# A decoder layer on eight cores: keys and values projected first, own squares summed by TensorE

### What is the reference?

```python
h = rms_norm(x, g_pre)                      # x: 2048 rows of 1024, float32
proj = einsum('bsd,dc->bsc', h, w_in)       # 3328 columns
rq, rk, rv, rg, aq, ak, av, ag = split(proj)
ret = retention(rq, rk, rv) * silu(rg)      # 4 heads of 128, chunks of 128; all earlier rows enter the state
att = swa_sink_attention(aq, ak, av, sinks) * silu(ag)   # window 128: own rows and the tile before them
out = einsum('bsc,cd->bsd', concatenate([ret, att]), w_out)
x = x + rms_norm(out, g_post)
```

### What was edited?

The order of own units becomes `akav` (tiles 0, 1, 2), `aq`, `ag` and the rest. The third row tile is loaded and split among the first steps. The unturned copies of these three tiles are no longer loaded: VectorE squares the turned tile in place, and TensorE multiplies it by a column of ones, eight plain float32 products for each tile. In the stage of the early tiles the fourth late weight gets a buffer of its own (`late_sb`), loads of rows move in the queue, and squares, row norms and one spread of scales change their places.

```diff
-UNITS = [(b, t) for b in range(len(BLOCKS)) for t in range(B_TILES[b])]
-UNITS.remove((1, 2))
-UNITS.insert(UNITS.index((2, 1)), (1, 2))
+
+AKAV = BLOCKS.index("akav")
+UNITS = [(b, t) for b in [AKAV] + [b for b in range(len(BLOCKS)) if b != AKAV] for t in range(B_TILES[b])]
 OWN_UNITS = len(UNITS)
-BANKED = [u for u in UNITS if u[1] < OWN]
+BANKED = [u for u in UNITS if u[0] != AKAV]
...
+for _piece, _ks in ((("w", 1, 0), (0, 1)), (("x", 0), (0, 1, 2, 3)), (("x", 1), (0, 1, 2, 3)), (("w", 1, 0), (2, 3)),
+                    (("x", 2), (0, 1, 2, 3)), (("w", 1, 1), (4, 5)), (("x", 0), (4, 5, 6, 7)),
+                    (("x", 1), (4, 5, 6, 7)), (("w", 1, 1), (6, 7)), (("x", 2), (4, 5, 6, 7)), (("w", 0, 0), (0,)),
+                    (("w", 0, 0), (1,)), (("w", 0, 1), (2, 3)), (("w", 0, 2), (4, 5)), (("w", 0, 3), (6, 7))):
+    FIRST_STEPS += [(_piece, _ks)] if _piece[0] == "x" else [(_piece, (_k,)) for _k in _ks]
+    EARLY_LOADS.append((_piece, _ks))
+EARLY_LOADS += [("ident", None), (("w", 2, 0), None), (("w", 2, 1), None)]
...
+AKAV_TURNS = [(0, (0, 1)), (1, (0, 1)), (0, (2, 3)), (1, (2, 3)), (2, (0, 1, 2, 3)), (0, (4, 5)), (1, (4, 5)),
+              (0, (6, 7)), (1, (6, 7)), (2, (4, 5, 6, 7))]
...
-PIECES = [("w", 2, 2), ("w", 2, 3), ("x", 2), ("n", 1), ("n", 2)]
+PIECES = [("w", 2, 2), ("w", 2, 3)]
...
-HOME = [(3, 2, 0, 1, 4)[n % HOMES] for n in range(20)] + [3, 2, 0, 4, 1, 2]
+HOME = [(3, 4, 0, 1, 2)[n % HOMES] for n in range(18)] + [1, 2, 4, 0, 1]
...
-        t_k = [kept_pair[:, 0:SEC], kept_pair[:, SEC:DM], kept_late, kept_pair[:, 0:SEC]]
+        t_k = [kept_pair[:, 0:SEC], kept_pair[:, SEC:DM], kept_late, late_sb[:, :]]
...
             def load_t4(j):
-                if j < 3:
-                    sp.wait_ge(t_lo, 2 * HALF_KT)
-                else:
-                    sp.wait_ge(t4_lo, 1)
+                sp.wait_ge(t_lo, 2 * HALF_KT)
                 sp.dma_start(t_k[j], w_k_late[j, :, :]).then_inc(t_k_in[j], 16)
...
             for s in range(PAIRS):
+                if s + 2 < PAIRS:
+                    load_rows(chunk_b(s + 2))
                 if s + 1 < PAIRS:
                     load_b2(s + 1)
                     load_a2(s + 1)
-                if s + 2 < PAIRS:
-                    load_rows(chunk_b(s + 2))
-                    load_a1(s + 2)
                 if s + 3 < PAIRS:
                     load_rows(chunk_a(s + 3))
                 if s + 2 < PAIRS:
+                    load_a1(s + 2)
                     load_b1(s + 2)
...
+            def first_tile(b, t, k):
+                x_step = first_step_of(("x", t), k)
+                w_step = first_step_of(("w", b, k // (KT // W_PIECES[b])), k)
+                rows = prev_part if t == OWN else partial(x_part, t)
+                width = 2 * P if b == AKAV else SEC
+                for xp, wp in passes:
+                    pe.wait_ge(*((first_hi, max(x_step, w_step) + 1) if xp + wp == 0 else
+                                 (first_lo, (w_step if wp else x_step) + 1)))
+                    mm = nc.tensor.matmul(own_bank(b, t)[:, 0:width], rows(xp, k), w_part(b, wp, k),
+                                          start=(k == 0 and xp + wp == 0), stop=(k == KT - 1 and xp == 1))
+                if k == KT - 1:
+                    mm.then_inc(unit_done, 1)
+
+            def norm_sum(n):
+                raw = early_home["x", n]
+                pe.wait_ge(half_made, 2)
+                pe.wait_ge(own_squared, n + 1)
+                for k in range(KT):
+                    mm = nc.tensor.matmul(ps_turn[:, n:n + 1], raw[:, P * k:P * (k + 1)], one, start=(k == 0),
+                                          stop=(k == KT - 1))
+                mm.then_inc(norm_summed, 1)
+
             def first_units():
-                for p in range(W_PIECES[0]):
+                for t, ks in AKAV_TURNS:
+                    for k in ks:
+                        first_tile(AKAV, t, k)
+                for k in range(KT):
                     for t in range(OWN):
-                        for k in (2 * p, 2 * p + 1):
-                            x_step, w_step = first_step_of(("x", t), k), first_step_of(("w", 0, p), k)
-                            for xp, wp in passes:
-                                pe.wait_ge(*((first_hi, max(x_step, w_step) + 1) if xp + wp == 0 else
-                                             (first_lo, (w_step if wp else x_step) + 1)))
-                                mm = nc.tensor.matmul(own_bank(0, t)[:, :], x_part(t, xp, k), w_part(0, wp, k),
-                                                      start=(k == 0 and xp + wp == 0),
-                                                      stop=(k == KT - 1 and xp == 1))
-                        if p == W_PIECES[0] - 1:
-                            mm.then_inc(unit_done, 1)
+                        first_tile(0, t, k)
+                    if k >= KT - 1 - OWN:
+                        norm_sum(k - (KT - 1 - OWN))
...
                     plain_state(1)
-                    spread_rho(1)
                 if s == PAIRS - 1:
                     ret_score(0)
 
                 product(nth_product("P6", s) - 1)
+                if s == 0:
+                    spread_rho(1)
...
             left_high("P7", 0)
+            t4_high(3)
             scale_p1(0)
-            t4_high(3)
             left_high("P1", 1)
+            x_square(8)
...
                 keep_p16(s)
                 left_high("P3", s)
-                if s + 2 < PAIRS:
-                    x_square(chunk_a(s + 2))
...
+                if s + 3 < PAIRS:
+                    x_square(chunk_a(s + 3))
...
             def own_square(n):
-                raw, here = staged(("n", n))
-                dve.wait_ge(*here)
-                nc.vector.scalar_tensor_tensor(out=raw, in0=raw, scalar=1.0, in1=raw, op0=ALU.mult, op1=ALU.mult,
-                                               accum_out=ss[:, n:n + 1]).then_inc(own_squared, 1)
+                raw = early_home["x", n]
+                dve.wait_ge(first_lo, last_step(("x", n)))
+                nc.vector.tensor_tensor(raw, raw, raw, ALU.mult).then_inc(own_squared, 1)
 
             def row_var(n):
-                if n < OWN:
-                    dve.wait_ge(own_squared, n + 1)
-                else:
-                    dve.wait_ge(squared, n - OWN + 1)
-                nc.vector.tensor_scalar(zs[:, n:n + 1], ss[:, n:n + 1], 1.0 / DM, EPS, ALU.mult,
+                if n <= OWN:
+                    dve.wait_ge(norm_summed, OWN + 1)
+                    squares = ps_turn[:, n:n + 1]
+                else:
+                    dve.wait_ge(squared, n - OWN)
+                    squares = ss[:, n:n + 1]
+                nc.vector.tensor_scalar(zs[:, n:n + 1], squares, 1.0 / DM, EPS, ALU.mult,
                                         ALU.add).then_inc(var_ready, 1)
 
...
+            for i, (piece, ks) in enumerate(FIRST_STEPS):
                 first_low(i)
-            w_low(1, 0)
-            w_low(1, 1)
-            own_square(0)
-            row_var(0)
+                if piece[0] == "w" and piece[1] != AKAV and ks[0] in (2, 4, 6):
+                    own_square(ks[0] // 2 - 1)
             w_low(2, 0)
+            for n in range(OWN + 1):
+                row_var(n)
             w_low(2, 1)
+            w_low(2, 2)
             gate_scales(0)
-            w_low(2, 2)
+            gate_scales(1)
             w_low(2, 3)
-            x_low(2)
-            own_square(1)
-            row_var(1)
             keep_turned(0)
-            gate_scales(1)
             w_low(3, 0)
-            row_var(2)
             make_gate("ag", 0)
...
+            row_var(7)
             left_low("P2", 0)
             make_s4(0)
             left_low("P7", 0)
-            for j in range(3):
+            pair_scales(1)
+            t4_make(3)
+            for j in range(HALF_KT):
                 t4_low(j)
-            row_var(7)
-            t4_make(3)
-            pair_scales(1)
-            t4_low(3)
             scale_a(1, 0)
             for s in range(PAIRS):
                 nxt, late = s + 1 < PAIRS, s == PAIRS - 1
...
```

More of the change, by code:

```diff
@@ L135 @@
 HOMES = STAGES + 2
-HOME = [(3, 2, 0, 1, 4)[n % HOMES] for n in range(20)] + [3, 2, 0, 4, 1, 2]
+HOME = [(3, 4, 0, 1, 2)[n % HOMES] for n in range(18)] + [1, 2, 4, 0, 1]
 A_STAGE, B_STAGE, N_STAGE = (HOME[PIECES.index(("n", n))] for n in (5, 3, 4))
-SPLIT = [("w", 1, 0), ("w", 1, 1), ("w", 2, 0), ("w", 2, 1)] + [p for p in PIECES if p[0] != "n"]
+SPLIT = [("w", 2, 0), ("w", 2, 1)] + [p for p in PIECES if p[0] == "w"] + [("x", 3), ("h", 2)]
 OUT_PIECES = [(half, c, kp) for half in ("att", "ret") for c in range(2) for kp in range(2)]
@@ L186, in layer @@
         diag = sb("diag", [P, P])
-        first_act = sb("first_act", [P, 1])
+        late_sb = sb("late_sb", [P, SEC])
         ss = sb("ss", [P, SLOTS])
@@ L200, in layer @@
         rv_s = sb("rv_s", [P, OWN, RET_HEADS])
-        oss = sb("oss", [P, OWN, 2])
-        oz = sb("oz", [P, OWN])
```

(107 more changed lines are left out.)

21 lines of the change are left out of this document (2 added, 19 removed).

### What did one profiled run look like?

One profiled execution on the slowest core, in us unless ns is written; L12 is line 12 of the kernel. 1 busy time (PEld: TensorE's weight loads), 2 busy tenths in 40 slices (PEclk: granted clock), 3 DMA queues, 4 the chain that ended last, 5 costly groups with the idle time before them and its releaser, 6 DMA issues.

```text
span 303.4 us, 4781 instructions; the slowest of 8 cores (295.6 to 303.4 us)
## 1 busy us (share of the span) xinstructions
PE 286.3 (94%) x1411; PEld 237.9 (78%) x1411; DVE 197.1 (65%) x401; ACT 144.5 (48%) x299; POOL 13.9 (5%) x25
## 2 busy tenths in 40 slices
PE   7779999999999996997999999999999999999992
PEld 6559888888888885776888887788888888789881
DVE  1667869789888777456358637747935852827643
ACT  4666699868455252326237236507612634224030
POOL 0000000000001100001001000100100000000100
PEclk9999999999999999597999999999999999999999
DMA  6899979876992604243124114313112104642303
GB/s 149 243 325 322 329 220 327 283 206 192 234 314 98 173 0 127 84 104 105 37 87 154 36 37 132 111 37 104 36 37 77 62 2 143 207 113 76 159 1 137
DMA packets 16152, 42.62 MB, mean 140 GB/s; under 512 B 2048, under 2 KB 3200, under 8 KB 16128
## 3 DMA queue, kind: packets, MB, share of 16 engines
q1 hardware_dynamic: 15984, 42.32, 45.2%
q10 hardware_dynamic: 144, 0.00, 0.0%
HBM read 41.27 MB, written 1.05 MB: 139 GB/s over the span
## 4 chain that ended last, share of the span: by engine, by line
PE 74%; DMA 8%; DVE 5%; issue 5%; ACT 3%; SPq 3%; DVEq 0%; POOLq 0%; ACTq 0%
PE proj L770 35%; PE proj L649 18%; PE proj L874 7%; PE ps_state L709 4%; DMA v_own<-w_akav 3%; SPq L495 3%; PE proj L817 2%; DMA stage<-x_rows 2%; DMA score<-w_k_late 2%; PE ps_pair L649 1%; DMA biased<-w_k_late 1%; PE ps_pair L786 1%; ACT x_sb L1071 1%; PE ps_pair L790 1%; DVE x_sb L1414 1%
## 5 line engine op out<-in xcount | busy, mean ns | idle before, releaser
L770 PE MATMUL proj<-w_sb,x_sb 128*128 128x512 f32 x504 | 125.4, 405 | 2.7 <-ACT tok L1095 2.7
L770 PEld LDWEIGHTS proj<-w_sb,x_sb 128*128 128x128 f32 x504 | 95.9, 194 | 23.3 <-issue 3.5
L649 PE MATMUL proj<-w_sb,x_sb 128*128 128x512 f32 (+1 forms) x384 | 84.8, 379 | 1.4 <-DVE w_sb L1275 1.4
L649 PEld LDWEIGHTS proj<-w_sb,x_sb 128*128 128x128 f32 x384 | 68.3, 188 | 14.6 <-issue 1.8
L1414 DVE TENSOR_TENSOR x_sb<-stage,x_sb 128x512 fp32r<-128x512 f32 x30 | 20.5, 685 | 35.1 <-ACT x_sb L1071 35.0
L1071 ACT CAST x_sb<-stage 128x512 fp32r<-128x512 f32 x30 | 18.5, 623 | 30.7 <-PE proj L770 26.2
L628 POOL TENSOR_TENSOR rs<-zs,minus_half 128x1 f32<-128x1 f32 x16 | 10.4, 653 | 204.1 <-DVE zs L1346 204.1
L988 ACT ACTIVATE stage<-stage 128x1024 f32<-128x1024 f32 x13 | 13.8, 1061 | 7.9 <-DMA stage<-x_rows 7.9
L1090 ACT COPY tok<-proj 128x512 f32<-128x512 f32 x6 | 3.5, 586 | 26.8 <-PE proj L770 26.8
L676 PE MATMUL proj<-w_sb,x_sb 128*128 128x512 f32 x48 | 13.3, 410 | 2.4 <-ACT x_sb L1138 1.8
L1275 DVE SCALAR_TENSOR_TENSOR w_sb<-stage,gain,w_sb 128x512 fp32r<-128x512 f32 x20 | 13.9, 748 | 1.5 <-ACT w_sb L997 1.4
(11 more groups left out here) (171 smaller groups left out, 343.2 us busy)
## 6 DMA issues: line engine op xcount, KB each, us to landing
stage<-x_rows SPq DMA_DIRECT2D x16, 512.0 KB, 5.4
stage<-x_turned SPq DMA_DIRECT2D x24, 256.0 KB, 2.7
stage<-w_blocks SPq DMA_DIRECT2D x10, 512.0 KB, 5.7
kv_sb<-w_blocks SPq DMA_DIRECT2D x8, 512.0 KB, 5.9
stage<-w_out_att SPq DMA_DIRECT2D x4, 512.0 KB, 3.9
stage<-w_out_ret SPq DMA_DIRECT2D x4, 512.0 KB, 3.7
biased<-w_pairs SPq DMA_DIRECT2D x3, 512.0 KB, 6.3
stage<-x_turned SPq DMA_DIRECT2D x8, 128.0 KB, 7.3
```

The lines of the kernel that those rows point to most:

```text
L649: mm = nc.tensor.matmul(bank[:, 0:width], rows(xp, k), w_part(b, wp, k), start=(first and k == ks[0] and xp + wp == 0), stop=(last and k = ...
L770: mm = nc.tensor.matmul(bank[:, :], left(g, xp)[:, k, :], w_sb[:, RIGHT_SLOT[p], wp, k, :], start=(p in ("P1", "P5", "P2") and k == 0 and ...
```

### How fast was the old version?

| | |
|---|---|
| time, median of 3 runs | 317.38 us (305.23 to 324.59) |
| time of the profiled execution | 305.21 us |
| its span on the slowest core (core 7) | 303.4 us |
| spans of the 8 cores | 295.6 to 303.4 us |
| TensorE (PE) busy | 286.3 us, 94% |
| VectorE (DVE) busy | 197.1 us, 65% |
| ScalarE (ACT) busy | 144.5 us, 48% |
| moved by DMA | 42.62 MB |
| mean granted TensorE clock, core 7 and core 5 | 0.981 and 0.997 |

### What did the forecast say?

TensorE, busy 94% of the span, was taken to bound the kernel. From 305.2 us, 2 (front), 5 (waits at the pairs) and 3 (clock) were subtracted to give 295 us, range 288 to 306.

### Faster or slower?

Change in run time: +1.4%.

The kernel with the change is slower: ratio to the kernel before 1.0137, 95% interval 1.0072 to 1.0201, which is about 4 us; the interval ends just above 2%. Its median is 307.82 us (306.65 to 310.81, 4 runs), beside 311.31 us (303.46 to 324.59, 4 runs) for the kernel before. The second median contains disturbed executions, so the ratio, which leaves them out, is the number to go by. The profiled execution took 306.76 us, with a span of 305.2 us on its slowest core (core 6).

The account below looks back on a forecast made before the run.

Parts of the forecast that it names:

- Keys and values first feed TensorE, both first units end near 29 us, front gain 2 us: At the front: less weight needed for first work, so TensorE is fed; both units end near 29 instead of about 31.9.
- the price of the sums: At the front: 24 plain float32 products for the sums of squares, at most 5.3 us, taken as 3 for one-column width.
- when the queries can start: At the front: TensorE has 9.2 us of keys and values, then 10.9 of queries, from 5.5 us on.
- The late norms hold VectorE and the gate weights for about 1 us: At the front: the norms, now late, hold VectorE and gate weights for about 1 us, leaving a front gain of 2.
- 5 of the 5.9 us of waits at the pairs go, and 3 us of clock come back: Start of the pairs: 3.2 us diagonal wait and 2.7 for ScalarE's copy mostly go; about 3 us of clock return.
- The strongest other side, 306 us: Squares delay VectorE's query-weight splits, norm products cost 5.3 us, pair wait only moves: no change; within 2% had 0.23.

### Why was the prediction wrong?

The prediction was 295 us (288 to 306), and the kernel got slower. The main cause is the one-column products that sum the squares: the 24 of them cost 5.1 us of TensorE, the engine that bounds the kernel, and the rest of the new front won only 0.5 us. With 21 of the 24 left out, the changed kernel went from 1.0137 to 0.994 of the kernel before. With 24 added to the kernel before, in the same three groups of eight, that kernel went to 1.0227 (1.0113 to 1.034).

Below, the turning of the keys is the point on TensorE that both kernels reach after the same projections, and the numbers are means over the eight cores where nothing else is said.

- **Keys and values first feed TensorE, both first units end near 29 us, front gain 2 us.** This step failed, and it is the one that turned the sign: the turning of the keys came 4.6 us later (59.27 against 54.68 us). It held two errors. The first is the price of the sums. They were taken at 3 us because they are one column wide, although eight products of 128 columns cost 1.78 us in the trace; measured, eight of one column cost 1.70, so 5.1 us in all. The width is nearly free here, and what is paid is something each product has anyway; that it is the loading of the square tile, which the profile lists once for every record, fits but was not tested. The Trainium skill ("FP8 and Floating Point Precision", section "TensorE Precision Notes") says that true float32 takes four passes through the array; the trace shows two records for each such product and does not count passes.
- **The other error of that step, and the larger one: when the queries can start.** The forecast let TensorE work from 5.5 us on without a wait, so that the queries start at 14.7 us (5.5 + 9.2). They started at 19.2 us, 4.5 later, where the sums were 2.1 over their forecast. TensorE began the keys at 6.9 us and then waited in pieces for row tiles that had just landed and been split. By the turning of the keys the new order without the sums is only 0.5 us ahead (59.27 - 5.1 = 54.2, against 54.68). Keys and values first need three row tiles and their own weights, ten loads of 256 KB, before they are done. Six of eight cores moved 181 to 230 GB/s in 8 to 12 us, where the kernel before moved 242 to 334; over the forecast's whole window, 4.00:22.70, the rate was the old one (266 to 311 GB/s). Filling the gap ahead of the keys with six more warm-up products kept the clock at 1.00 from 4 to 16 us and changed nothing: ratio 1.0156 (1.0121 to 1.0191). Why these loads are slower just there stays open.
- **The late norms hold VectorE and the gate weights for about 1 us.** Right in kind: TensorE waited 0.5 us for a gate weight that VectorE splits behind the row norms.
- **5 of the 5.9 us of waits at the pairs go, and 3 us of clock come back.** This step failed too in its size. The wait on the diagonal went as forecast, from 3.2 us to 0.3 or none, but the waits did not become fewer: TensorE waited 4.2 us around the start of the pairs before and 4.6 us after. Two waits of 1.2 us took the place of the one: ScalarE now copies the fourth late weight ahead of the scaled product, and a split waits behind a square. The wait for ScalarE's copy of a sum is 1.5 to 2.3 us on every core, where it was 0 to 2.2 before, since that copy stands behind another sum whose rows arrive only then. What came back fits the clock alone, about 1.6 us as an estimate, so that the stage gave 1.2 us and not 8. Two readings helped the error: the 5.9 us were those of the slowest core, and 0.6 of its 2.7 us behind the copy lay at later pairs (0.24 at 188.73 us, 0.33 at 262.86). On the kernel before, the moves at the pairs alone gave a ratio of 0.9848 (0.9781 to 0.9915), about 4.6 us; there too the mean core gained less (2.0 us behind the second plain state sum), and the slowest more, as the clock stayed at 1.00 on all cores. Inside the full change the copy's wait on core 6 was again followed by a fall of the clock (0.83 in 140:150, with 12 products in 4.58 us instead of 3.00).
- **The strongest other side, 306 us:** it named the full price of the sums, a pair stage whose wait only moves, and squares that delay VectorE while it splits query weights. The first came true and the second in good part; the third did not show, as TensorE has no wait between the first query product and the last of the sums. The time was 307.82 us. That it lies so near 306 is in part luck, since the late start of the queries was not in that sum.

The sum as measured, at the end of TensorE's work: 5.1 (sums) - 0.5 (keys first, with its late norms; what is left over at the turning of the keys) - 0.3 - 0.9 (pairs) = 3.4 us later.

### What carries over to other kernels?

A reduction that is moved to the engine that bounds the kernel has to be priced by products of that type with the same square tile, however few columns they have, and not by its arithmetic: here eight of one column took 1.70 us and eight of 128 columns 1.78. A new order at the start of a kernel has to be priced by when each piece of the first work lands, and not by the mean rate over the stage. When a change has two parts at two places, milestones that both kernels pass (a turning, a state sum) on every core tell what each part gave, where the total hides a gain of 1.5% behind a larger loss. One such stretch, on cores without a wait in it, gave the price of the 24 products as 5.1 us, where the four whole runs lay between 307.23 and 329.98 us. A wait that is taken away is worth only the distance to the next one that was waiting behind it.

### What did the runs show that was not expected?

Plain float32 products of one column let TensorE's clock fall as idle time does. Twenty-four in a row took 7.8 us, and the granted clock went from 1.00 to 0.68 and then 0.50 on core 4, reaching 1.00 again only in 44:48; it fell on all eight cores. Three groups of eight, with 1.5 us of wide products between them, left it at 1.00. The Trainium skill ("TensorE: Matmul & The Clock Gate", section "What's actually happening") has the gate set by how busy the array has been lately. If busy is read from the profile, this trace does not agree: its row shows the engine busy all the time, 8.00 of 8.00 us, and the clock at 0.68.

A wait of 2 us at the pairs can cost twice, but need not. In the kernel after, waits of 1.98, 2.08 and 2.23 us (cores 2, 6 and 7) were followed by 12 products in 4.58 or 4.59 us, and waits of 1.47, 1.57, 2.08, 2.17 and 2.27 us (cores 3, 5, 4, 0 and 1) by the same 12 products in about 3.00 us. With sixteen warm-up products instead of ten, a wait of 1.82 us (core 2) was followed by 4.58 us and one of 3.26 us (core 4) by 2.97. So the length of the wait alone does not decide it. The slowest core decides, so such a fall of the clock counts as soon as one core has it.
